# RWKV units of a hybrid diffusion step: full transposes in the level loop, unpacked state matmuls, and a new order of steps

### What does this kernel compute?

```python
def wkv_scan(r, w, k, v, z, b, s0, reverse):
    def step(s, inp):
        r_t, w_t, k_t, v_t, z_t, b_t = inp
        sz = jnp.einsum('bhvk,bhk->bhv', s, z_t)
        s = s * w_t[:, :, None, :] + sz[..., None] * b_t[:, :, None, :] + v_t[..., None] * k_t[:, :, None, :]
        return s, jnp.einsum('bhvk,bhk->bhv', s, r_t)
    s_final, o = lax.scan(step, s0, xs, reverse=reverse)
```

### Which lines change?

Three things. In X the transposes of TTm, eight 64 x 64 products with the identity, become two transposes of 128 x 128, issued ahead of the products with N; T reads the new layout. In QMms the same 24 matmuls are issued with the chunk p outermost, then the head, and the three products of a head one after the other, where before the quadrants alternated from one matmul to the next. The lists of steps of all four engines have a new order.

```diff
-ORDER_PE = ["ZU", "X0", "lora", "QMq", "T0", "QMms", "X1", "cum", "T1", "S0", "X2", "S1", "T2",
-           "O", "F1", "out", "X3", "tr", "T3", "in", "X4", "A", "T4", "Nt", "AV", "F2"]
-ORDER_ACT = ["ZU", "X0", "tanh", "X1", "eW", "exps", "X2", "X3", "out", "tr", "X4", "Nt", "AV",
-            "F2"]
-ORDER_DVE = ["F0", "kk", "lora", "T0", "F1a", "QM", "kkb", "T1", "S0", "b", "S1", "T2", "til",
-            "bon", "T3", "O", "dP", "A0", "A1", "F1b", "T4", "in", "T0i", "F2"]
-ORDER_POOL = ["kk", "TTp", "F0", "Bb"]
+ORDER_PE = ["X0", "ZU", "T0", "lora", "X1", "QMq", "T1", "QMms", "X2", "cum", "S0", "T2", "X3",
+           "S1", "tr", "T3", "F1", "O", "A", "out", "F2", "X4", "in", "Nt", "T4", "AV"]
+ORDER_ACT = ["X0", "ZU", "X1", "tanh", "eW", "X2", "exps", "X3", "tr", "F2", "out", "X4", "Nt",
+            "AV"]
+ORDER_DVE = ["kk", "F0", "T0", "lora", "kkb", "T1", "F1a", "QM", "b", "S0", "T2", "til", "S1",
+            "bon", "F1b", "T3", "O", "A1", "A0", "dP", "in", "T0i", "T4", "F2"]
+ORDER_POOL = ["TTp", "F0", "kk", "Bb"]
...
                     for i in range(CT):
-                        for pair in (((0, 0), (1, 1)), ((1, 0), (0, 1))):
-                            for k in range(2):
-                                for c, hp in pair:
-                                    h = 2 * i + hp
-                                    at = slice(P * k + HD * i, P * k + HD * i + HD)
-                                    if k == 0:
-                                        mm(ps[half(hp), 4 * z + c, at], Nm[z][half(c), h, :], TTm[z][half(c), h, :], start=True, stop=True)
-                                    else:
-                                        last = mm(ps[half(hp), 4 * z + c, at], TTm[z][half(c), h, :], ident[half(c), half(c)], start=True, stop=True)
+                        tr(ps[:, 4 * z + i, P:2 * P], TTm[z][:, 2 * i:2 * i + 2, :].rearrange("p a c -> p (a c)"), ident)
+                    for i in range(CT):
+                        for c, hp in ((0, 0), (1, 1), (1, 0), (0, 1)):
+                            h = 2 * i + hp
+                            last = mm(ps[half(hp), 4 * z + c, HD * i:HD * i + HD], Nm[z][half(c), h, :], TTm[z][half(c), h, :], start=True, stop=True)
...
-                            last = mm(ps[half(c), 4 * z + hp, HD * i:HD * i + HD], XT[z][half(hp), c, 1, HD * i:HD * i + HD],
+                            last = mm(ps[half(c), 4 * z + hp, HD * i:HD * i + HD], XT[z][half(hp), i, 1, HD * c:HD * c + HD],
                                       XT[z][half(hp), c, 0, HD * i:HD * i + HD], start=True, stop=True)
...
-                    for i in range(CT):
-                        for pair in (((0, 0), (1, 1)), ((1, 0), (0, 1))):
-                            for k in range(3):
-                                for p, hp in pair:
-                                    c, r, h = half(p), half(hp), 2 * i + hp
-                                    hs = slice(HD * h, HD * h + HD)
-                                    m_, s_ = (slice(q + HD * i, q + HD * i + HD) for q in (P, 2 * P))
-                                    if k == 0:
-                                        mm(ps[r, 4 * z + p, m_], ZU[z][c, h, 0, :], Bbar[z][c, hs], start=True, stop=True)
-                                    elif k == 1:
-                                        mm(ps[r, 4 * z + p, s_], Bbar[z][c, hs], ZU[z][c, h, 1, :], start=True, stop=False)
-                                    else:
-                                        last = mm(ps[r, 4 * z + p, s_], Kbar[z][c, hs], vals[c, hs], start=False, stop=True)
+                    for p in range(2):
+                        c = half(p)
+                        for h in range(HH):
+                            r, i = half(h % 2), h // 2
+                            hs = slice(HD * h, HD * h + HD)
+                            m_, s_ = (slice(q + HD * i, q + HD * i + HD) for q in (P, 2 * P))
+                            mm(ps[r, 4 * z + p, m_], ZU[z][c, h, 0, :], Bbar[z][c, hs], start=True, stop=True)
+                            mm(ps[r, 4 * z + p, s_], Bbar[z][c, hs], ZU[z][c, h, 1, :], start=True, stop=False)
+                            last = mm(ps[r, 4 * z + p, s_], Kbar[z][c, hs], vals[c, hs], start=False, stop=True)
```

### Where does the old version spend its time?

How to read it: one execution, slowest core, us unless ns; L and a number is a source line. 1 busy time by engine, 2 the same in 40 slices (tenths; PEclk the granted TensorE clock), 3 DMA queues, 4 the chain that set the end, 5 groups by cost and what they waited for, 6 DMA issues and landing times.

```text
span 2485.5 us, 47005 instructions
## 1 busy us (share of the span) xinstructions
PE 2245.0 (90%) x20585; PEld 2038.5 (82%) x20585; DVE 1356.6 (55%) x2279; ACT 946.2 (38%) x1419; POOL 93.9 (4%) x140
## 2 busy tenths in 40 slices
PE   4889999999956878886995999999999999999996
PEld 3579999999935767665995999999999998887885
DVE  4965545877767687873436444444344443445444
ACT  5744444444444444442223333233323333333332
POOL 1000000000030111110000000000000000000000
PEclk9999999999967899997997999999999999999998
DMA  9976666766441001004323343434343433333331
GB/s 298 347 254 208 218 206 216 228 203 211 161 92 27 8 3 33 4 6 154 119 86 135 122 133 120 135 119 136 119 135 119 133 122 154 139 132 118 120 135 51
DMA packets 283052, 338.97 MB, mean 136 GB/s; under 512 B 9453, under 2 KB 268131, under 8 KB 280608
## 3 DMA queue, kind: packets, MB, share of 16 engines
q1 hardware_dynamic: 281008, 329.77, 40.5%
q0 software_dynamic: 1840, 6.20, 1.0%
HBM read 328.43 MB, written 10.28 MB: 136 GB/s over the span
## 4 chain that ended last, share of the span: by engine, by line
PE 51%; DVE 3%; ACT 1%; DMA 1%; issue 0%; POOL 0%; SPq 0%; POOLq 0%; DVEq 0%; ACTq 0%
PE ps L589 17%; PE ps L590 17%; PE ps L591 17%; DVE u_buf L1673 1%; DMA ring<-in_w_out_dram 1%; DVE h_f L1719 0%; PE ps L957 0%; DVE h_split L1662 0%; ACT arena L1222 0%; DVE h_f L1739 0%; DVE ring L1718 0%; DVE w_split L1299 0%; DVE arena L1657 0%; DVE arena L1718 0%; ACT w_split L1037 0%
## 5 line engine op out<-in xcount | busy, mean ns | idle before, releaser
L1299 DVE TENSOR_TENSOR w_split<-ring,w_split 128x1024 fp32r<-128x1024 f32 (+1 forms) x584 | 704.9, 1220 | 764.6 <-ACT w_split L1037 764.0
L1037 ACT ACTIVATE w_split<-ring 128x1024 fp32r<-128x1024 f32 (+1 forms) x584 | 603.4, 1052 | 915.7 <-PE ps L591 880.0
L589 PE MATMUL ps<-h_split,w_split 128*128 128x384 f32 x1776 | 596.8, 336 | 15.7 <-DVE w_split L1299 15.7
L590 PE MATMUL ps<-h_split,w_split 128*128 128x384 f32 x1776 | 595.3, 335 | 0.0
L591 PE MATMUL ps<-h_split,w_split 128*128 128x384 f32 x1776 | 595.2, 335 | 0.0
L589 PEld LDWEIGHTS ps<-h_split,w_split 128*128 128x128 f32 x1776 | 334.7, 188 | 18.4 <-issue 10.3
L590 PEld LDWEIGHTS ps<-h_split,w_split 128*128 128x128 f32 x1776 | 334.6, 188 | 0.0
L591 PEld LDWEIGHTS ps<-h_split,w_split 128*128 128x128 f32 x1776 | 334.6, 188 | 0.0
L589 PE MATMUL ps<-w_split,h_split 128*128 128x256 f32 x960 | 274.3, 286 | 7.9 <-DVE w_split L1299 7.9
L590 PE MATMUL ps<-w_split,h_split 128*128 128x256 f32 x960 | 273.2, 285 | 0.0
L591 PE MATMUL ps<-w_split,h_split 128*128 128x256 f32 x960 | 273.1, 284 | 0.0
(11 more groups left out here) (346 smaller groups left out, 2531.4 us busy)
## 6 DMA issues: line engine op xcount, KB each, us to landing
ring<-in_w_mod_dram SPq DMA_DIRECT2D x96, 1024.0 KB, 6.2
ring<-in_w_up_dram SPq DMA_DIRECT2D x88, 1024.0 KB, 5.1
ring<-in_w_in_dram SPq DMA_DIRECT2D x46, 1024.0 KB, 5.6
ring<-in_w_down_dram SPq DMA_DIRECT2D x44, 1024.0 KB, 5.2
ring<-in_w_out_dram SPq DMA_DIRECT2D x16, 1024.0 KB, 5.4
arena<-in_x_sample_dram SPq DMA_DIRECT2D x4, 1024.0 KB, 11.1
x_mid<-arena SPq DMA_DIRECT2D x1, 3072.0 KB, 10.2
h_f<-x_mid SPq DMA_DIRECT2D x1, 3072.0 KB, 12.9
```

What stands on the lines that cost most here:

```text
L589: mm(o_, lh, rh, start=start, stop=False)
L590: mm(o_, lh, rl, start=False, stop=False)
L1037: AC(wh[n % SPLITS][:, 0:width(n)], arrived(n), ACT.Copy).then_inc(s_hi, 1)
L1299: V.tensor_tensor(wl[n % SPLITS][:, 0:w], arrived(n), wh[n % SPLITS][:, 0:w].bitcast(F32), ALU.subtract).then_inc(s_lo, 1)
```

### How long did it take before?

| | |
|---|---|
| time, median of 3 runs | 2487.39 us (2484.73 to 2488.11) |
| profiled execution | 2487.39 us, span 2485.5 us |
| PE (TensorE) busy | 2245.0 us (90%) |
| PEld (weight load) busy | 2038.5 us (82%) |
| DVE (VectorE) busy | 1356.6 us (55%) |
| ACT (ScalarE) busy | 946.2 us (38%) |
| POOL (GpSimd) busy | 93.9 us (4%) |
| 1000 to 1050 us, in the RWKV stage | PE 39.40, DVE 44.10, ACT 20.68 us busy |

### What happened to the run time?

Slower: a run takes 0.73% more time than it did.

| kernel | median, us | ratio to the kernel before, 95% interval |
|---|---|---|
| before | 2487.75 (2484.73 to 2490.75) | |
| changed | 2505.11 (2504.78 to 2508.64) | 1.0073 [1.0055, 1.0091] |

The change makes the kernel 0.7% slower, 17.4 us by the medians. The profiled execution took 2507.26 us, its span is 2505.5 us; PE is busy for 2275.9 us of it (2245.0 before) with 19,325 matmuls in place of 20,585.

The account below looks back on a forecast made before the run. The prediction took the stage of 18 RWKV units as the bound, where TensorE work longer than the wait it fills lengthens the stage one for one. Sum: 2487 + 25 - 5 - 12 = 2495 us, range 2468 to 2522.

Parts of the forecast that it names:

- +25 for QMms: RWKV units: QMms, with six records in a row in one quadrant, takes about 2.2 us, adding 1.4 us a unit, 25 us.
- -5 for X: X in each level: removing about 0.27 us of packed records and adding 0.22 us saves 0.05 us, 5 us over 90 levels.
- -12 us for the lists of steps: RWKV units: A issued before X4 and X0 not behind T4's update give back 0.7 us a unit net, 12 us.
- new waits: In the RWKV units under the new orders: S0 and T2 behind QM, tr behind til; already netted in the 0.7 us a unit.
- The other side: Longer QMms only fills VectorE waits: its 25 us vanish, order gives 12 and X 5, ending at 2470 us; chance of faster 0.33.

### Why was the prediction right in sign, and where its three terms went wrong?

The kernel became 17.4 us slower, from 2487.75 to 2505.11 us; forecast was 2495 us, slower, within 2468 to 2522. The main cause was named: the state matmuls of the step QMms, which no longer change the quadrant of the array from one matmul to the next. The step takes 1.72 us in place of 1.05, 18 times, and with its old order put back in the changed kernel 14 of the 17 us were gone (2491.2 us). But the change in time is more than twice the forecast 8 us, and none of the three terms, +25 for QMms, -5 for X and -12 us for the lists of steps, came out as put. That the sum came as near as it did is partly luck: a term that was 13 us too large stood against two that took off 17 us, most of which did not come.

**QMms: right cause, term too large.** The prediction reckoned the step at 2.2 us in place of 0.81 (from its first record to the start of the next step), on the ground that the records of a run of six in one quadrant are worked one after the other and neighbouring runs overlap only a little: 25 us. By first record to end of last the step takes 1.72 us in place of 1.05, so 0.67 x 18 = 12 us. What failed is the overlap: two records start every 0.06 us, since a run overlaps nearly fully with the run before or behind it in another quadrant. In the old order, which changes quadrant from one matmul to the next, four start in the same time. With the new QMms alone on the kernel before the time was 2499.0 us, 10 us more. Exchanging its two outer loops, so that from one run to the next the rows of the array change as well, left the step at 1.71 us; so which quadrant follows is not the reason, and what remains is the three products in a row in one quadrant.

**The transposes in X: wrong in sign.** The prediction took away 0.27 us of packed products and added two transposes of 0.11 us each, a saving of 0.05 us a level and 5 us in all. X became longer, 0.83 us in place of 0.74. The products that went did take about 0.28 us with them (0.46 us are left of 0.74). What was mis-sized are the transposes: from the first of them to the first small product it is 0.37 us and not 0.22. The spacing of 0.11 us was read inside a row of transposes; in X the second starts 0.17 us behind the first, as it does at the start of a row of eight too, and the small product another 0.20 behind the second. The latter is the change between small and full matmuls, which the prediction left out. The first 64 x 64 product after a 128 x 128 transpose starts only 0.07 us before the transpose ends, and so does a transpose after small products, while the old X started 0.20 to 0.22 us before the end of the small steps ZU, QMms and O. In the trace of the kernel that has only the new X, each X pays for the change inside, and 38 of its entries, behind ZU, QMms or O without a wait, pay it once more: 90 x 0.09 us is 8 us, 38 x 0.13 is 5 us. Alone on the kernel before, the new X took 2502.8 us against 2489.6, 13 us more; with the old X put back in the changed kernel the time fell from 2505.1 to 2498.5 us. So it is the second cause in the changed kernel, and on the kernel before it costs as much as QMms (13 and 10 us, with overlapping intervals). The Trainium skill says, in TensorEngine Tiling (Array Packing), section Key Properties, that changing the tiling mode drains TensorE and that tiles operate independently; by the 0.07 us against 0.20 to 0.22 us here, the trace agrees with the first in that the overlap nearly goes, and by the four records at a time against two it agrees with the second as long as neighbouring matmuls lie in different tiles.

**The lists of steps: the wait was right, the net gain too large.** The prediction expected the step Nt to wait less for the masks, and a gain of 12 us net of new waits. The wait shrank as foreseen, over the whole stage from 26.8 to 12.4 us, but other waits took its place. Between the kernel with the new steps under the old lists and the changed kernel, whose steps are the same, Nt's wait falls from 24.2 to 12.4 us, while the foreseen wait of the transposes tr for VectorE's step til comes with 7.3 us and X waits 5 us longer for VectorE: all waits together fall only from 57.4 to 54.0 us. Under the old lists the new steps took 2514.8 us, so the new lists give 7 us by the ratios (1.0101 against 1.0073) and 10 by the medians, with intervals that overlap. On the kernel before, the same lists gave nothing (2491.8 against 2489.5 us). Clear of noise they gain only where the new X stands without the new QMms, 10 us by the ratios (1.0052 against 1.0012): there X costs 13 us under the old lists and nothing under the new ones. Why it is free there was not taken apart.

**The other side.** It was held possible that a longer QMms only fills waits for VectorE, with an end at 2470 us. It does so at most in part: against its 12 us of longer records, the four pairs of kernels that differ in QMms alone differ by 5, 10, 12 and 15 us by the ratios. The 5 us are those with the old X under the new lists.

**The granted clock** was not in the prediction. In the profiled execution of the changed kernel it fell to 0.50 for some 14 and 10 us at two starts of head groups. It is not the main cause: with the new lists alone, whose stage ran at 0.95 in the profiled execution, the time was 2491.8 us. But it adds a little. The kernel with the loops of QMms exchanged, whose step lengths differ by 0.02 us from the changed kernel's, ran its stage at 0.99 in place of 0.96, and 7 us faster (319.4 against 326.7 us) in the profiled executions. Over whole executions, of the changed kernel two with a mean clock of 0.954 took 2507.3 and 2508.6 us, and three at 0.957 to 0.959 took 2505.0 on average. At these last clocks 17 executions of the kernel before took 2490.3 on average, so that 15 of the 17 us remain at like clocks. With kk, the VectorE step that the pause waits for, moved behind the first update the pause only moved, and the time stayed at 2508.0 us. No kernel without the pause was run.

### What carries over to other kernels?

When many small matmuls share the array, order them so that each lies in another quadrant than the one before, and look at how many start together in the timeline; runs of three matmuls in one quadrant halved the rate of starts here. Don't compare a full-size operation with packed small ones by their spacing inside one kind: add what each change of kind costs, on entering and on leaving. And test the parts of a combined change apart and together, as the lists of steps were worth nothing with the old steps and 10 us where only the transposes were new. A wait that shrinks is a gain only after the waits that grow in its place are taken off.

### What did the runs show of the hardware?

- A change between 64 x 64 and 128 x 128 matmuls takes away the overlap of their ends: 0.07 us of overlap in place of 0.20 to 0.22. Full transposes in a row start 0.11 us apart, but the second 0.17 us behind the first; two of them ahead of small products hold the first of these back for 0.37 us.
- Runs of six 64 x 64 records in one quadrant still overlap in pairs, two starts every 0.06 us; with quadrants alternating it is four. The starts then leave the order of the program: at 1003.38 us a record of the next head's first product (L806) starts together with the first record of the third product (L808) of the head before, whose second record starts at 1003.44.
- The granted clock reacts in the middle of the stage. In the changed kernel TensorE first waited 1.76 us, and the windows around it read (from and to, length, busy us and records of PE, PEld, DVE, ACT, POOL; then the granted clock, DMA share, GB/s):

```profile
890.00:900.00 10.00, 8.14 (x220) 6.57 (x218) 9.30 (x24) 3.65 (x7) 1.84 (x3) 1.00 0.01 2
900.00:915.00 15.00, 13.13 (x201) 10.42 (x203) 9.73 (x26) 4.72 (x11) 4.22 (x4) 0.56 0.01 3
915.00:925.00 10.00, 8.58 (x234) 6.93 (x230) 7.68 (x21) 3.67 (x8) 1.40 (x2) 0.98 0.01 3
```

PE is then busy for 13.13 of 15 us with as few as 201 records, at 0.56, close to the lower of its two levels (1.2 of 2.4 GHz); a busy PE says nothing of its rate. At the same place in the changed kernel with the old QMms, also behind a wait of 1.76 us, the windows read

```profile
897.50:902.50 5.00, 3.33 (x92) 2.83 (x94) 3.41 (x10) 1.72 (x4) 2.27 (x1) 0.66 0.01 3
902.50:920.00 17.50, 14.75 (x410) 11.82 (x404) 14.80 (x40) 7.76 (x16) 3.54 (x5) 1.00 0.01 3
```

so the clock was back after 3 to 4 us. Why it stays low for longer in one than in the other is open.
